# Gate logits in fp32 column tiles, one scan of the decay sums, values stationary in head pairs: a hybrid decoder layer on eight cores

## The chip, the cores and the metric

The kernel runs on the 8 cores of one Trainium2 chip. Each core makes one block of 128 of the 1024 tokens; nothing is exchanged between cores, so each of them projects the keys and values of the tokens that its own block may see. The metric is the device time of one execution in microseconds (us), of the slowest core. TensorE (PE) multiplies, ScalarE (ACT) and VectorE (DVE) move and transform, GpSimd (POOL) and SyncE (SP) issue most DMAs.

## The reference

```python
hn = rmsnorm(h, mix_pre_norm[i]);  z = hn @ w_in[i]
q, k, v, f_logit, g = jnp.split(z, [...], axis=-1)          # 8 heads of 64
log_f = jax.nn.log_sigmoid(f_logit + b_forget[i])
att = fox_attention(q, k, v, log_f)     # softmax(q k/8 + c[t] - c[s]), c = cumsum(log_f), causal
gm = chunked_spatial_gating(g, ...)     # gelu, norm per group, mixing over 128 positions
mixed = concat([rmsnorm(att, g_att), rmsnorm(gm, g_gm)])
h = h + rmsnorm(mixed @ w_out[i], mix_post_norm[i])
a, b = jnp.split(rmsnorm(h, ffn_pre_norm[i]) @ w_ffn_in[i], 2, axis=-1)
h = h + rmsnorm((silu(a) * b) @ w_ffn_out[i], ffn_post_norm[i])
h = h + sigmoid(rmsnorm(h) @ w_ple_gate[i]) * rmsnorm(p[i] @ w_ple[i], ple_norm[i])
```

One layer, 1024 tokens, 1024 channels, d_ff 2816, everything fp32.

## The kernel before

Every large product is made of three: each fp32 operand is split into a high part that TensorE's fast fp32 format holds and the low rest, and `products` (L431 to L433) multiplies high with high, low with high, high with low. The split of a weight unit (128 x 1024 numbers, two channel tiles of 128 x 512) is one ACT copy (high, L816) and one DVE subtraction (low, L1102) into one of four `w_split` slots. Units come in the order `STREAM` over SP's queue into `raw` slots, some of which are opened as tokens, keys and values are done with. Each engine runs its own hand-written list in order; semaphores with constant counts tie them.

The stages on PE, in order. **Keys**: over eight channel tiles k, `keys_of(k, ...)` for the banks of `K_PASSES[0]` as the tokens `x_t` arrive, ahead of it `forget(k - 1)` (L484, L486: the gate weights' high and low columns, 40 and 8 wide, against 512 tokens); then the other banks in two more passes, with `sum_by_token` (L495) and `spread_rstd` (L503) between. **Values** for all tokens, then gate values, queries and gates of the own block. On ACT and DVE meanwhile the gate logits become decay sums: bias, log-sigmoid, a scan on 8 partitions, written to `c_scratch`, from where POOL broadcasts one `bias` row per head to 128 partitions. There are five bias buffers, so the rows of heads 5 to 7 are loaded when a score has freed one.

**Attention** per head: `scores` (L601, L605), the sum with the bias and its minimum on DVE (L1241), the exponential on ACT (L929), `turn_probs` (L617: eight transposes into banks 4 and 5), the moves to SBUF by ACT (`move_first`, L936) and DVE (`move_second`, L1250), and `attend` (L626: eight matmuls of 64 columns, the transposed probabilities stationary). PE's list interleaves them: transposes of head n, scores of n + 2, attend of n - 1. ACT and DVE also split one weight unit after the moves of heads 1, 2, 3 and 5. Then **output**: four units for gm, a norm and four transposes for att (L632), four units for att, the embedding product (L685). **FFN**: eleven chunks with the hidden rows turned (L723) and multiplied out; **gate** and the last sum. Between the FFN and the gate stand 20 matmuls of no use (`warm`, L469), as do 45 at the start.

## Time and profile before

| | us |
|---|---|
| median of the shown runs | 304.0 (302.53 and 305.46) |
| the profiled execution | 301.62 |
| span of its slowest core, 7 | 299.9 |
| spans of the other cores | 292.7 to 299.1 |

The span goes from the first to the last instruction of a core. In the rows a busy time is a union over the instructions of an engine; "x" is how many. PEclk is the granted share of TensorE's 2.4 GHz. A fp32 matmul (not split) stands as two records.

### The profile page before, as it was taken

How to read it: one execution, taken by the hardware profiler on the slowest of the kernel's cores; microseconds unless marked ns; L12 is line 12 of the kernel's file. 1: busy time of each engine (PE TensorE's matmuls, PEld its weight loads, DVE VectorE, ACT ScalarE, POOL GpSimd, SP SyncE). 2: the span in 40 equal slices, each digit the busy share in tenths (PEclk: the TensorE clock that was granted, in tenths of full speed). 3: DMA queues.
4: the chain of work that ended last, by engine and by line, in shares of the span. 5: the costliest groups of instructions: out<-in, count | busy, mean ns of one | idle time of the engine just before them, and what ended most of it. 6: DMA issues, size and time to landing. Idle time of an engine off the chain costs nothing.

```text
span 299.9 us, 3808 instructions; the slowest of 8 cores (292.7 to 299.9 us)
## 1 busy us (share of the span) xinstructions
PE 283.7 (95%) x1407; PEld 230.1 (77%) x1407; DVE 208.3 (69%) x249; ACT 196.4 (65%) x265; POOL 15.2 (5%) x36
## 2 busy tenths in 40 slices
PE   6799999999999999999779999999999999998794
PEld 6477788888888888888669875778888888886574
...
GB/s 158 317 307 329 199 2 0 0 140 74 70 21 212 303 319 251 72 282 301 282 314 311 326 324 277 294 333 334 340 340 333 318 322 334 344 383 45 0 3 70
DMA packets 23474, 67.37 MB, mean 225 GB/s; under 512 B 2216, under 2 KB 7336, under 8 KB 23456
## 3 DMA queue, kind: packets, MB, share of 16 engines
...
q10 hardware_dynamic: 288, 0.52, 0.7%
q8 instruction: 11, 0.18, 0.3%
...
HBM read 66.56 MB, written 0.56 MB: 224 GB/s over the span
## 4 chain that ended last, share of the span: by engine, by line
PE 80%; DMA 9%; DVE 4%; ACT 4%; issue 2%; ACTq 0%; DVEq 0%
PE ps L431 22%; PE ps L433 22%; PE ps L432 22%; DMA bias<-c_scratch 6%; PE ps L626 3%; DMA head<-x_head 2%; PE ps L617 2%; PE ps L706 1%; PE ps L486 1%; PE ps L484 1%; PE ps L685 1%; ACT w_split L816 1%; PE ps L723 1%; PE ps L692 1%; PE ps L503 1%
## 5 line engine op out<-in xcount | busy, mean ns | idle before, releaser
L1102 DVE TENSOR_TENSOR w_split<-raw,w_split 128x1024 fp32r<-128x1024 f32 x34 | 40.8, 1220 | 27.4 <-ACT w_split L816 27.1
L1102 DVE TENSOR_TENSOR w_split<-raw_late,w_split 128x1024 fp32r<-128x1024 f32 x41 | 49.0, 1220 | 4.1 <-ACT w_split L816 3.3
L816 ACT ACTIVATE w_split<-raw 128x1024 fp32r<-128x1024 f32 x34 | 35.0, 1054 | 17.7 <-PE ps L433 17.4
L816 ACT ACTIVATE w_split<-raw_late 128x1024 fp32r<-128x1024 f32 x41 | 42.8, 1057 | 3.7 <-PE ps L433 3.0
L431 PE MATMUL ps<-w_split,h_t 128*128 128x512 f32 (+1 forms) x108 | 41.7, 386 | 0.6 <-DVE w_split L1102 0.6
L433 PE MATMUL ps<-w_split,h_t 128*128 128x512 f32 (+1 forms) x108 | 40.5, 375 | 0.0
L432 PE MATMUL ps<-w_split,h_t 128*128 128x512 f32 (+1 forms) x108 | 40.4, 374 | 0.0
L431 PE MATMUL ps<-w_split,xs 128*128 128x512 f32 x88 | 34.4, 390 | 0.0
L433 PE MATMUL ps<-w_split,xs 128*128 128x512 f32 x88 | 34.3, 389 | 0.0
L432 PE MATMUL ps<-w_split,xs 128*128 128x512 f32 x88 | 34.2, 389 | 0.0
L431 PE MATMUL ps<-xs,w_split 128*128 128x512 f32 x62 | 25.0, 403 | 0.1
L432 PE MATMUL ps<-xs,w_split 128*128 128x512 f32 x62 | 24.7, 398 | 0.0
L433 PE MATMUL ps<-xs,w_split 128*128 128x512 f32 x62 | 24.6, 397 | 0.0
L431 PEld LDWEIGHTS ps<-w_split,h_t 128*128 128x128 f32 x108 | 20.3, 188 | 4.8 <-issue 1.0
L1102 DVE TENSOR_TENSOR w_split<-raw_more,w_split 128x1024 fp32r<-128x1024 f32 x19 | 22.5, 1221 | 1.2 <-ACT w_split L816 0.9
L433 PEld LDWEIGHTS ps<-w_split,h_t 128*128 128x128 f32 x108 | 20.3, 188 | 3.7
L432 PEld LDWEIGHTS ps<-w_split,h_t 128*128 128x128 f32 x108 | 20.4, 189 | 3.1
L816 ACT ACTIVATE w_split<-raw_more 128x1024 fp32r<-128x1024 f32 x19 | 19.8, 1057 | 1.2 <-PE ps L433 1.2
L433 PEld LDWEIGHTS ps<-w_split,xs 128*128 128x128 f32 x88 | 16.5, 188 | 3.4
L431 PEld LDWEIGHTS ps<-w_split,xs 128*128 128x128 f32 x88 | 16.5, 188 | 3.4
L432 PEld LDWEIGHTS ps<-w_split,xs 128*128 128x128 f32 x88 | 16.5, 188 | 3.4
L431 PE MATMUL ps<-w_split,hid_t 128*128 128x512 f32 x44 | 17.4, 397 | 0.9 <-DVE hid_t L1349 0.9
...
## 6 DMA issues: line engine op xcount, KB each, us to landing
raw_late<-weights SPq DMA_DIRECT2D x44, 512.0 KB, 13.0
raw<-weights SPq DMA_DIRECT2D x34, 512.0 KB, 10.5
raw_more<-weights SPq DMA_DIRECT2D x20, 512.0 KB, 12.2
bias<-c_scratch POOLq DMA_DIRECT2D x8, 512.0 KB, 16.6
raw_late<-x_t SPq DMA_DIRECT2D x7, 512.0 KB, 13.1
raw_x<-weights SPq DMA_DIRECT2D x5, 512.0 KB, 17.4
...
ws<-ws_t POOLq DMA_DIRECT2D x1, 512.0 KB, 9.3
```

The source lines that it names most:

```text
L431: nc.tensor.matmul(bank, a_high, b_high, start=first, stop=False)
L432: nc.tensor.matmul(bank, a_low, b_high, start=False, stop=False)
L433: return nc.tensor.matmul(bank, a_high, b_low, start=False, stop=last)
L484: nc.tensor.matmul(rows[0:LOW_AT + HEADS], wf_split[:, k, :], xs[:, tok, 0, k, :], start=k == 0, stop=False, skip_group_check=True)
L486: mm = nc.tensor.matmul(rows[0:HEADS], wf_split[:, k, 0:HEADS], xs[:, tok, 1, k, :], start=False, stop=k == KT - 1, skip_group_check=True)
L503: mm = nc.tensor.matmul(ps[:, SUM_BANK + t // 4, t % 4 * P:(t % 4 + 1) * P], x_rstd[:, t:t + 1].broadcast_to([P, P]), ident[:, :], start=T ...
L617: mm = nc.tensor.transpose(ps[:, 4 + half, kb % 4 * P:(kb % 4 + 1) * P], probs[hd % 3][:, kb * P:(kb + 1) * P], ident[:, :])
L626: mm = nc.tensor.matmul(ps[:, 6, ch], probs_t[hd % 2][:, kb, :], values_sb[:, kb, ch], start=kb == 0, stop=kb == CHUNKS - 1)
L685: mm = nc.tensor.matmul(ps[:, 4 + c, :], p_raw[:, k, :], w[:, c * BANK:(c + 1) * BANK], start=k == 0, stop=k == 1)
L692: mm = nc.tensor.transpose(ps[:, bank, k * P:(k + 1) * P], src[:, (2 * q + k) * P:(2 * q + k + 1) * P], ident[:, :])
L816: ins = act.activation(as_slot(slot, w_split[SPLIT[n][0]][:, 0, :]), raw[slot], ACT.Copy)
L1102: ins = dve.tensor_tensor(as_slot(slot, w[:, 1, :]), raw[slot], as_slot(slot, w[:, 0, :].bitcast(fp32)), ALU.subtract)
```

## The change

1. The gate logits: the tokens as they arrive, unsplit, are multiplied with gain times gate weights (`wf_gained`, 32 columns, 8 of them used), four matmuls of 256 tokens per channel tile, each in its own 32 columns of the array and on its own 32 PSUM partitions. Everything up to the log-sigmoid then works on 128 partitions x 256; four small DMAs bring the quarters to one row per head for the scan.
2. Keys: five banks in the first pass, then one, then two, bank by bank in parts. From the second token tile on, weights come and are split in halves. The inverse root is spread through one bank in two halves.
3. The first high half of the weights is made by DVE; eight more warm-up matmuls wait for the first tokens.
4. POOL: `gain_mix`, `gain_post`, `gain_ffn_post` are issued behind the last bias row; reach and penalty rows later.
5. `attend` works on a pair of heads with the values stationary (64 columns each), alternating between the two halves of the array, and gives channels by queries. The row sums are inverted, spread over 64 partitions per head by matmul (`spread_sums`), and the squares are summed over channels by a matmul with ones (`sum_channels`). No transposes of att. `move_first` of heads 6 and 7 is DVE's.
6. End: the last output product bank by bank (`last_out`), 5 and 10 more warm-up matmuls behind waits, the root for the embedding after the last hidden high part, the first embedding product after two more weight splits.

```diff
@@ -34,12 +34,14 @@
 UNIT = 1024
 FF = 256
 FF_CHUNKS = D_FF // FF
-K_PASSES = (range(0, 4), range(4, 6), range(6, 8))
-F_BANK, SUM_BANK = 4, 6
+K_ORDER = (0, 1, 2, 3, 4, 5, 7, 6)
+K_PASSES = ((0, 1, 2, 3, 4), (5,), (7, 6))
...
@@ -405,14 +444,15 @@
 
                     pool.wait_ge(unit_used, V_DONE)
                     pool.dma_start(p_raw[:, :, :], p_t).then_inc(p_in, 16)
-                    pool.wait_ge(split_made, LAST_IN_X + 1)
-                    row(gain_mix, gains[G_MIX:G_MIX + 1, :], gain_mix_in)
-                    row(gain_post, gains[G_POST:G_POST + 1, :], gain_post_in)
-                    pool.wait_ge(unit_used, U_GU + 4)
-                    row(gain_ffn_post, gains[G_FFN_POST:G_FFN_POST + 1, :], gain_ffn_post_in)
+                    pool.memset(ones_wide[:, :], 1.0).then_inc(wide_made, 1)
                 if hd >= len(bias):
                     pool.wait_ge(scored, hd - len(bias) + 1)
                 row(bias[hd % len(bias)], c_scratch[hd:hd + 1, :], bias_in[hd % len(bias)])
+            pool.wait_ge(split_made, LAST_IN_X + 1)
+            row(gain_mix, gains[G_MIX:G_MIX + 1, D_ATT:D_MODEL], gain_mix_in)
+            row(gain_post, gains[G_POST:G_POST + 1, :], gain_post_in)
+            pool.wait_ge(unit_used, U_GU + 4)
+            row(gain_ffn_post, gains[G_FFN_POST:G_FFN_POST + 1, :], gain_ffn_post_in)
             pool.wait_ge(p_turned, 2 * HEADS)
             row(gain_ple, gains[G_PLE:G_PLE + 1, :], gain_ple_in)
 
@@ -471,6 +511,8 @@
 
             pe.wait_ge(consts_made, 8)
             warm(WARM_UP, 7)
+            pe.wait_ge(first_in[0], 16)
+            warm(FIRST_IN_WARM, 7)
 
 
 
...
-                    nc.tensor.matmul(rows[0:LOW_AT + HEADS], wf_split[:, k, :], xs[:, tok, 0, k, :],
-                                     start=k == 0, stop=False, skip_group_check=True)
-                    mm = nc.tensor.matmul(rows[0:HEADS], wf_split[:, k, 0:HEADS], xs[:, tok, 1, k, :],
-                                          start=False, stop=k == KT - 1, skip_group_check=True)
-                if k == KT - 1:
-                    mm.then_inc(f_done, 1)
+                for g in range(4):
+                    if k == 0:
+                        tokens = first_tokens(g // 2)[:, g % 2 * QUARTER:(g % 2 + 1) * QUARTER]
+                    else:
+                        tokens = raw[RAW[AT["x", k]][0]][:, g * QUARTER:(g + 1) * QUARTER]
+                    mm = nc.tensor.matmul(ps[ROWS * g:ROWS * (g + 1), F_BANK, 0:QUARTER], wf_gained[:, k, :], tokens,
+                                          start=k == 0, stop=k == KT - 1, skip_group_check=True, tile_position=(0, ROWS * g))
+                if k == 0:
+                    mm.then_inc(first_forgot, 1)
...
                 w, tok = w_split[0], slice(0, 4)
-                pe.wait_ge(first_high, 2)
+                pe.wait_ge(first_high, 1)
+                pe.wait_ge(first_w_high, 1)
                 for part in range(3):
-                    if part == 1:
-                        pe.wait_ge(first_split, 2)
+                    if part > 0:
+                        pe.wait_ge(first_split, part)
                     for b in (0, 2):
                         at = b // 2 * P
                         nc.tensor.matmul(ps[:, b, :].rearrange("p (c t) -> p c t", c=4),
-                                         w[:, (0, 1, 0)[part], at:at + P], xs[:, tok, (0, 0, 1)[part], 0, :],
+                                         w[:, (0, 0, 1)[part], at:at + P], xs[:, tok, (0, 1, 0)[part], 0, :],
                                          start=part == 0, stop=False)
 
             for k in range(KT):
...
+                pe.wait_ge(split_made, AT[("half", k) if k >= 2 else ("w", U_K)] + 1)
+                keys_of(k, w_split[k // 2], (1, 3, 4) if k == 0 else K_PASSES[0])
+
             for k in range(KT):
                 keys_of(k, w_split[k // 2], K_PASSES[1])
-                if k == 0:
-                    spread_rstd()
-
-            pe.wait_ge(rstd_row_ready, 1)
-            for k in range(KT):
-                mm = keys_of(k, w_split[k // 2], K_PASSES[2])
-                if k % 2 == 1:
-                    mm.then_inc(unit_used, 1)
+                if k == 1:
+                    sum_by_token()
+                if k == 4:
+                    spread_rstd(0)
+                if k == 6:
+                    spread_rstd(1)
+
+            for part in (range(0, 4), range(4, 6), range(6, 8)):
+                for b in K_PASSES[2]:
+                    if part[0] == 0:
+                        pe.wait_ge(*((rstd_row_ready, 2) if b == SPREAD_BANK else (f_scaled, 4)))
+                    for k in part:
+                        mm = keys_of(k, w_split[k // 2], (b,))
+                mm.then_inc(unit_used, len(part) // 2)
 
 
             for k in range(KT):
                 w = unit_ready(U_V + k // 2)
                 for t in range(CHUNKS):
                     if k == 0:
-                        pe.wait_ge(k_scaled, v_bank(t) + 1)
...
-            def attend(hd):
-                pe.wait_ge(p_first_moved, hd + 1)
-                pe.wait_ge(p_second_moved, hd + 1)
-                ch = slice(hd * HEAD_DIM, (hd + 1) * HEAD_DIM)
-                for kb in range(CHUNKS):
-                    mm = nc.tensor.matmul(ps[:, 6, ch], probs_t[hd % 2][:, kb, :], values_sb[:, kb, ch],
-                                          start=kb == 0, stop=kb == CHUNKS - 1)
+            def attend(pair, between=lambda: None):
+
+                for half in range(2):
+                    if half == 1:
+                        between()
+                    pe.wait_ge((p_first_moved, p_second_moved)[half], 2 * pair + 2)
+                    for kb in range(4 * half, 4 * half + 4):
+                        for a in range(2):
+                            hd = 2 * pair + a
+                            mm = nc.tensor.matmul(att_at(pair)[a * HEAD_DIM:(a + 1) * HEAD_DIM, :],
+                                                  values_sb[:, kb, hd * HEAD_DIM:(hd + 1) * HEAD_DIM], probs_t[a][:, kb, :],
+                                                  start=kb == 0, stop=kb == CHUNKS - 1)
                 mm.then_inc(pv_done, 1)
+
+            def spread_sums():
+
+                pe.wait_ge(sums_inverted, 1)
+                for hd in range(HEADS):
+                    pair, a = divmod(hd, 2)
+                    mm = nc.tensor.matmul(ps[a * HEAD_DIM:(a + 1) * HEAD_DIM, SUMS_BANK, pair * P:(pair + 1) * P],
+                                          row_inv[:, hd:hd + 1].broadcast_to([P, HEAD_DIM]), ident[:, :], start=True, stop=True)
+                mm.then_inc(sums_spread, 1)
+
+            def sum_channels():
+
+                pe.wait_ge(wide_made, 1)
+                for pair in range(PAIRS):
+                    pe.wait_ge(att_squared, 2 if pair == LAST else 1)
+                    mm = nc.tensor.matmul(ps[:, SQUARES_BANK, 0:P], ones_wide[:, :], att_square[:, pair, :],
+                                          start=pair == 0, stop=pair == LAST)
+                mm.then_inc(att_summed, 1)
...
-                if hd >= 1:
-                    attend(hd - 1)
-                if hd == HEADS - 1:
-                    pe.wait_ge(gm_ready, 1)
-                    turn(gv, 7, gm_turned)
-            attend(HEADS - 1)
+                if hd % 2 == 1 and hd < HEADS - 1:
+                    attend(hd // 2)
+
+            def turn_gm():
+                pe.wait_ge(gm_ready, 1)
+                turn(gv, 7, gm_turned)
+
+            spread_sums()
+            attend(LAST, turn_gm)
             pe.wait_ge(gm_split, 1)
             mixed_out(U_OUT_GM, 0, 0, mixed_rows(1))
+            sum_channels()
             mixed_out(U_OUT_GM + 1, 1, 0, mixed_rows(1))
 
             pe.wait_ge(scored, HEADS - 1)
             mixed_out(U_OUT_GM + 2, 0, 1, mixed_rows(1))
-            pe.wait_ge(att_ready, 1)
-            turn(att_gained, 1, att_turned)
             mixed_out(U_OUT_GM + 3, 1, 1, mixed_rows(1))
-            pe.wait_ge(att_split, 1)
             for c in range(2):
                 for n in range(2):
+                    pe.wait_ge(att_split, n + 1)
                     mixed_out(U_OUT_ATT + 2 * c + n, n, c, mixed_rows(0))
 
...
             warm(KEEP_WARM, H2_BANKS[3])
+            pe.wait_ge(y2_squared, 2)
+            warm(KEEP_WARM // 4, H2_BANKS[3])
+            pe.wait_ge(y2_rooted, 1)
+            warm(KEEP_WARM // 2, H2_BANKS[3])
             rows_first(y_gm, U_GATE, GATE_PARTS[0][0], H2_BANKS, h2_ready, h2_turned, h2_first_made, h2_split)
...
 
             exps(0)
             exps(1)
-            for n in range(HEADS):
+            for n in range(DVE_MOVES):
                 move_first(n)
...
                     root("gm", gm_squared, gm_rooted)
-                if n == 7:
-                    act.wait_ge(gm_turned, 1)
-                    act.activation(mix_t[1][:, 0, :, :], ps[:, 7, :].rearrange("p (k t) -> p k t", k=4), ACT.Copy
-                                   ).then_inc(gm_high, 1)
-
-            act.wait_ge(att_made, 1)
-            mean_square("att", att[:, :], junk[0][:, 0:D_ATT], D_ATT, att_squared)
-            root("att", att_squared, att_rooted)
-            high_units(U_OUT_ATT + 2)
-            act.wait_ge(att_turned, 1)
-            act.activation(mix_t[0][:, 0, :, :], ps[:, 1, :].rearrange("p (k t) -> p k t", k=4), ACT.Copy
-                           ).then_inc(att_high, 1)
+            act.wait_ge(sums_spread, 1)
+            act.activation(spread[:, :, :].rearrange("p k t -> p (k t)"), ps[:, SUMS_BANK, :], ACT.Copy
+                           ).then_inc(spread_ready, 1)
+            act.wait_ge(gm_turned, 1)
+            act.activation(mix_t[1][:, 0, :, :], ps[:, 7, :].rearrange("p (k t) -> p k t", k=4), ACT.Copy
+                           ).then_inc(gm_high, 1)
+
+            for n, pairs in enumerate((slice(0, LAST), slice(LAST, PAIRS))):
+                act.wait_ge(att_made, n + 1)
+                act.activation(att_square[:, pairs, :], att[:, pairs, :], ACT.Square, scale=D_ATT ** -0.5
+                               ).then_inc(att_squared, 1)
+            act.wait_ge(att_summed, 1)
+            act.activation(att_root[:, :], ps[:, SQUARES_BANK, 0:P], ACT.Sqrt, bias=eps[:, 0:1]).then_inc(att_rooted, 1)
+            high_units(U_OUT_ATT + 1)
+            for n in range(2):
+                pairs = slice(2 * n, 2 * n + 2)
+                act.wait_ge(att_ready, 2 * n + 2)
+                act.activation(mix_t[0][:, 0, pairs, :], att_gained[:, pairs, :], ACT.Copy).then_inc(att_high, 1)
             high_units(U_OUT_ATT + 4)
...
                 if j == 4:
                     act.wait_ge(h_squared, 1)
                     mean_square("e", ps[:, 4:6, :], junk[1][:, :].rearrange("p (b c) -> p b c", b=2), D_MODEL, e_squared)
-            root("e", e_squared, e_rooted)
             used(ffn_out(FF_CHUNKS - 2))
             hidden_high(FF_CHUNKS - 1)
+            root("e", e_squared, e_rooted)
             high_units(U_GATE + 2)
             for c in range(2):
...
+                                ).then_inc(p_first_moved, 1)
 
             score(0)
             score(1)
             for n in range(HEADS):
+                if n >= DVE_MOVES:
+                    move_first(n)
                 move_second(n)
+                if n == HEADS - 2:
+                    dve.wait_ge(exped, HEADS)
+                    dve.reciprocal(row_inv[:, :], row_sum[:, :]).then_inc(sums_inverted, 1)
                 if n + 2 < HEADS:
                     score(n + 2)
                 if n in OUT_GM_STEPS:
```

How the lists move. POOL's list around the bias rows of heads 5 to 7 (the numbers in the names are buffers), before:

```order
L407 DMA p_raw<-p_t 128x256 [waits unit_used]
L365 DMA gain_mix<-gains 128x1024 [waits split_made]
L365 DMA gain_post<-gains 128x1024
L365 DMA gain_ffn_post<-gains 128x1024 [waits unit_used]
L365 DMA bias_96<-c_scratch 128x1024 [waits scored]
L365 DMA bias_97<-c_scratch 128x1024 [waits scored]
L365 DMA bias_98<-c_scratch 128x1024 [waits scored]
```

and after:

```order
L446 DMA p_raw<-p_t 128x256 [waits unit_used]
L447 MEMSET ones_wide 128x128
L398 DMA bias_98<-c_scratch 128x1024 [waits scored]
L398 DMA bias_99<-c_scratch 128x1024 [waits scored]
L398 DMA bias_100<-c_scratch 128x1024 [waits scored]
L398 DMA gain_mix<-gains 128x512 [waits split_made]
L398 DMA gain_post<-gains 128x1024
L398 DMA gain_ffn_post<-gains 128x1024 [waits unit_used]
```

The three gain rows stand behind the three bias rows, and `gain_mix` is half as long. PE's list from the transposes of head 1 to the first `attend`, before:

```order
L617 MATMUL ps<-ident,probs_94 128x128 [waits p_first_moved,exped]
L617 MATMUL ps<-ident,probs_94 128x128 x3
L617 MATMUL ps<-ident,probs_94 128x128 [waits p_second_moved]
L617 MATMUL ps<-ident,probs_94 128x128 x3
L601 MATMUL ps<-keys_72,q_high 128x512 [waits scored]
L605 MATMUL ps<-keys_72,q_low 128x512
L601 MATMUL ps<-keys_72,q_high 128x512
L603 MATMUL ps<-causal_bf,ident_bf 128x128
L605 MATMUL ps<-keys_72,q_low 128x512
L626 MATMUL ps<-values_sb,probs_t_103 128x64 [waits p_second_moved,p_first_moved]
L626 MATMUL ps<-values_sb,probs_t_103 128x64 x7
```

and after, where the buffers of both heads of the pair are read:

```order
L669 MATMUL ps<-ident,probs_96 128x128 [waits p_first_moved,exped]
L669 MATMUL ps<-ident,probs_96 128x128 x3
L669 MATMUL ps<-ident,probs_96 128x128 [waits p_second_moved]
L669 MATMUL ps<-ident,probs_96 128x128 x3
L653 MATMUL ps<-keys_72,q_high 128x512 [waits scored]
L657 MATMUL ps<-keys_72,q_low 128x512
L653 MATMUL ps<-keys_72,q_high 128x512
L655 MATMUL ps<-causal_bf,ident_bf 128x128
L657 MATMUL ps<-keys_72,q_low 128x512
L682 MATMUL ps<-probs_t_105,values_sb 64x128 [waits p_first_moved]
L682 MATMUL ps<-probs_t_106,values_sb 64x128
```

`attend` now takes turns between the heads, waits for both moves of head 1, and no longer stands behind head 1's scores with data of head 0 alone. PE's list at the gates between the first and the second key tile, before:

```order
L432 MATMUL ps<-xs,w_split_49 128x512
L433 MATMUL ps<-xs,w_split_49 128x512
L484 MATMUL ps<-xs,wf_split 40x512
L486 MATMUL ps<-xs,wf_split 8x512
L484 MATMUL ps<-xs,wf_split 40x512
L486 MATMUL ps<-xs,wf_split 8x512
L431 MATMUL ps<-xs,w_split_50 128x512 [waits split_made]
```

and at the same kind of place, one tile on, after:

```order
L472 MATMUL ps<-xs,w_split_50 128x512
L473 MATMUL ps<-xs,w_split_50 128x512
L528 MATMUL ps<-raw_late_59,wf_gained 32x256 x4
L471 MATMUL ps<-xs,w_split_50 128x512 [waits split_made]
L472 MATMUL ps<-xs,w_split_50 128x512
```

Four matmuls of 512 tokens become four of 256, on tokens that were not split.

## Rows read from the trace of the kernel before

**Rows 1.** which engines are busy in the whole span (page, part 1)

```profile
PE 283.7 (95%) x1407; PEld 230.1 (77%) x1407; DVE 208.3 (69%) x249; ACT 196.4 (65%) x265; POOL 15.2 (5%) x36
```

**Rows 2.** windows of core 7: busy by engine, clock, DMA share, GB/s

```profile
11.00:14.50 3.50, 3.36 (x9) 2.13 (x8) 2.46 (x3) 3.50 (x5) 0.00 (x0) 0.52 1.03 317
66.30:127.10 60.80, 60.80 (x273) 50.40 (x273) 29.92 (x32) 35.03 (x40) 4.75 (x9) 1.00 0.59 167
127.10:147.90 20.80, 20.80 (x156) 17.99 (x154) 13.20 (x20) 13.66 (x22) 2.11 (x4) 1.00 1.00 277
147.90:152.10 4.20, 0.01 (x2) 0.03 (x1) 3.14 (x5) 1.72 (x3) 0.00 (x0) 0.86 1.00 324
152.10:167.60 15.50, 15.50 (x98) 14.79 (x99) 6.93 (x11) 7.17 (x11) 0.53 (x1) 0.71 1.00 336
183.60:278.90 95.30, 94.36 (x423) 75.84 (x424) 85.05 (x95) 79.49 (x103) 0.00 (x0) 1.00 0.90 302
```

**Rows 3.** timeline of PE in the old gates: start us, us, engine line op

```profile
18.01 0.40 PE L484 MATMUL ps<-xs,wf_split 128*40 128x512 f32 x1
18.24 0.40 PE L486 MATMUL ps<-xs,wf_split 128*8 128x512 f32 x1
...
18.94 0.39 PE L431 MATMUL ps<-xs,w_split 128*128 128x512 f32 x1
```

**Rows 4.** pieces of the chain that ended last: start us, us, what

```profile
161.00 1.87 PE ps L626 x16
...
179.44 3.43 PE ps L685 x8
```

**Rows 5.** timeline around the second head's moves; idle before in brackets

```profile
133.39 1.23 DVE L1241 CUSTOM_DVE_ANT_0 probs<-ps,bias 128x1024 f32<-128x1024 f32 x1 [0.47 <-PE ps L605]
...
134.66 1.15 ACT L929 ACTIVATE probs<-probs,neg_max 128x1024 f32<-128x1024 f32 x1 [2.00 <-DVE neg_max L1241]
...
135.01 1.22 PE L626 MATMUL ps<-values_sb,probs_t 128*128 128x64 f32 x10
...
135.81 0.58 ACT L936 ACTIVATE probs_t<-ps 128x512 f32<-128x512 f32 x1
135.87 0.68 DVE L1250 COPY probs_t<-ps 128x512 f32<-128x512 f32 x1
```

**Rows 6.** timeline around the bias row of head 5

```profile
125.63 0.53 POOL L365 DMA_DIRECT2D gain_mix<-gains  x1 [14.76 <-DVE w_split L1102]
...
130.00 0.53 POOL L365 DMA_DIRECT2D bias<-c_scratch  x1 [1.90 <-DVE neg_max L1241]
...
148.96 1.22 DVE L1241 CUSTOM_DVE_ANT_0 probs<-ps,bias 128x1024 f32<-128x1024 f32 x1 [6.66 <-DMA bias<-c_scratch]
...
152.10 0.45 PE L617 MATMUL ps<-ident,probs 128*128 128x128 f32 x1 [4.19 <-ACT probs_t L936]
```

**Rows 7.** DMA issues of the span: KB each, us to landing

```profile
gain_mix<-gains POOLq DMA_DIRECT2D x1, 512.0 KB, 11.2
```

**Rows 8.** core 0: its span, PE after its gap, and the clock behind it

```profile
core 0 of [0, 1, 2, 3, 4, 5, 6, 7], span 292.7 us
...
146.77 1.16 PE L617 MATMUL ps<-ident,probs 128*128 128x128 f32 x8 [1.50 <-ACT probs_t L936]
...
147.50:151.00 3.50, 3.50 (x16) 2.79 (x14) 1.29 (x4) 2.67 (x4) 0.00 (x0) 0.52 0.96 294
```

**Rows 9.** DMA issues from 243.4 to 243.6 us

```profile
raw_late<-weights SPq DMA_DIRECT2D x1, 512.0 KB, 17.4
```

**Rows 10.** timeline of the end of the FFN and of the gate

```profile
269.64 2.12 ACT L816 ACTIVATE w_split<-raw_late 128x1024 fp32r<-128x1024 f32 x2
...
272.56 1.28 ACT L832 ACT_TABLE_LOAD   x1
...
275.88 0.51 PE L431 MATMUL ps<-w_split,hid_t 128*128 128x512 f32 x1 [0.87 <-DVE hid_t L1349]
...
289.75 0.36 PE L431 MATMUL ps<-w_split,h_t 128*128 128x256 f32 x1 [0.56 <-DVE w_split L1102]
```

336 lines of the change are left out of this document (204 added, 132 removed).

## The prediction

> **What bounds the kernel now.** I read the page first, then the windows by stage, then the chain and the timeline where TensorE has gaps. TensorE is busy 95% of the span [rows 1], and from the first key matmul at 11.6 us to 147.9 us it never stops; the values and queries stage shows 60.80 us of work in a 60.80 us window, at full clock [rows 2]. So a matmul saved or added before the attention stage moves the end by its own length. The first exception is the attention stage. TensorE stands still for 4.2 us and then works 15.5 us at a mean granted clock of 0.71 [rows 2]. The timeline names the cause: the score of head 5 on DVE waited 6.66 us for a bias row from DMA, and the probabilities of that head reached TensorE 4.19 us late [rows 6]. The bias row was issued at 130.00 us on the POOL queue, behind three gain rows of the same size, the first at 125.63 us [rows 6]. Without the stand and the half clock the 40.5 us from first score to first output unit (20.8 + 4.2 + 15.5) would be about 20.8 + 15.5 x 0.71 = 31.8 us. The second exception is the end, with waits of 0.87 and 0.56 us [rows 10]. In the FFN the weights' DMA queue is 90% busy at 302 GB/s while TensorE works 94.4 of 95.3 us [rows 2].
>
> All sums are for the slowest core, 7, span 299.9 us, whose execution took 301.62 us; the shown runs were 302.53 and 305.46 (median 304.0). Core 0 needed 292.7 us for the same program, with a gap of 1.50 us in place of 4.19 [rows 8].
>
> **The change part by part.**
>
> *Start.* DVE gets the high half of the first weights, one more 128x512 copy (0.68 us by the row at 135.87 [rows 5]), partly before the tokens are there: +0.3 us until the low parts are split. Eight warm-up matmuls now follow the arrival of the tokens, so the stretch before the first keys has less idle time. In 11.0 to 14.5 us the clock was 0.52 on core 7 [rows 2]; kept at 2.4 GHz instead of 1.2, the six or so matmuls there take about half: -1.3 us (bounds -1.7 and 0). The key products are the same 192 matmuls in another order of banks, so they cost nothing by themselves.
>
> *Gates.* Before, each of 8 steps over the channels issues four narrow matmuls (40 and 8 columns wide) at one per 0.23 us, since 18.01 to 18.94 is 0.93 us [rows 3]: 8 x 0.93 = 7.4 us, all on TensorE and so all on the path. After, each step issues four fp32 matmuls of 256 tokens in four column tiles. A fp32 matmul of 512 columns is two records of 0.43 us each, from 8 records in 3.43 us [rows 4], so one of 256 is two records of 0.215. No row of before shows two column tiles at work together. One after the other they cost 8 x 0.215 = 1.72 us a step, 13.8 in all (+6.4 us); all four together 0.43, 3.4 in all (-4.0). I take the case between: matmuls start one after another as the program has them [rows 3], so the second record of a tile has to wait for its first, and the next tile's first record can run beside it, and four tiles take five record times, 1.07 us, 8.6 us in all: **+1.2 us**. The copy of the low row and the wait of pass 1 on it go; TensorE had no gap there, so that is worth nothing. The statistics and the spreading of the inverse root keep their 8 + 8 matmuls. The new waits (spreading through one bank in two halves) lie behind 9 and 6 key matmuls; +0.2 us.
>
> The Trainium skill, TensorEngine Tiling, section Tiling Modes, Key Properties, says that changing the tiling mode drains the engine. The rows of the old gates bear on that: their stationary sides are 40 and 8 columns wide, between 128-wide ones, and every start is still 0.23 us after the last [rows 3]; the trace does not agree there. By that rule the sum would be 4 us higher (a rival, below).
>
> *Decay sums.* The gate logits of the four quarters are handled by 128-row instructions and moved by four DMAs to one row per head. The chain runs beside the 60.8 us of values and queries [rows 2], at whose end the bias rows are first wanted; a few us of DMA in POOL's queue ahead of the bias loads are covered by that, and would cost their own length without it. 0.
>
> *Bias rows.* The three gain rows are moved behind the last bias row. The first late bias then starts with nothing of its queue ahead. The row at the head of that queue before took 11.2 us to land [rows 7], so I put it at about 138 to 141, with the next two at roughly 144 and 149, wanted at 143.6, 148.5 and 150.5. The stand of 4.2 us and the half clock behind it go: up to -8.6 us. What is late next is below. gain_mix (now half as large) is wanted only after head 7, near 157; it lands by about 151.
>
> *Attend.* Before: 8 matmuls a head with the probabilities stationary, 1.87 us [rows 4], 3.74 a pair. After: 16 matmuls a pair, 64 columns of values stationary, 128 queries moving, fp32, so 32 records of 0.107 us; one after another 3.5 us, two tiles at a time 1.75 us. The same argument as above gives exactly two at a time when the heads alternate, and I take 1.75. But the order changes: attend for a pair now stands right behind the scores that follow the odd head's transposes, and waits for the moves of that odd head. In the trace the odd head's moves of pair 0 start at 135.81 and 135.87 and last 0.58 and 0.68 us, because ACT first does the exponential of head 2 (134.66, 1.15 us), which waited for the score at 133.39. TensorE is free at 135.0, where attend of head 0 now starts [rows 5], and would wait until 136.5: 1.55 us. Carrying the same durations through (score 1.3, exponential 1.35 with its read, unit split 1.05 on ACT and 1.22 on DVE ahead of the move, all in the order of the program) I get waits of 2.5 us in pair 1 and 1.65 us in pair 2. The pairs then take 7.2, 8.1 and 7.3 us against 7.35 for two heads before: what the tiles save, the new waits take. The last pair, with both moves on DVE, the spread of the row sums (0.9 us), attend, the turn of gm and the wait for its split, takes 6.9 us. First score to first output unit: 4.0 to the first transposes, 1.95 + 1.9, then 1.55 + 1.75, 8.15, 7.3 and 6.9: 33.5 us for the 40.5. **-7.0 us.** These waits bring half clock: on core 0 a gap of 1.50 us was followed by 3.5 us at 0.52 [rows 8]. Three such gaps would be at most 3 x 1.7; much of it falls where TensorE waits anyway: **+2.0 us** (0 to 5).
>
> *Norm.* Between output units TensorE does four more 128x128 fp32 matmuls (0.9 us) and no longer the four transposes of att (0.45); the unit for att is split on DVE after the four gain products: +0.3. In all **+0.7 us**.
>
> *End.* The square root's table load (1.28 us at 272.56) moves behind the high half of the last hidden chunk, which TensorE waited for 0.87 us [rows 10]: -0.65. The last output product goes bank by bank, so that the first half's square starts one group of 3 matmuls earlier: -0.35. The embedding product moves behind two weight splits, and the wait of 0.56 us [rows 10] goes: -0.5. Cover for it: emb is not wanted before the gate, 5 us later. **-1.5 us.**
>
> *Weights' stock.* A faster TensorE eats weights sooner. A unit issued in 243.4 to 243.6 landed 17.4 us later, near 260.9 [rows 9], and ACT took it as the second of the pair at 269.64, so at 270.7 [rows 10]. That is the smallest stock, 9.8 us. The saving after 127 us is about 6 us, below 9.8, so this cover holds; what TensorE saves there beyond 9.8 us would be waited for.
>
> **Sum:** +0.3 - 1.3 + 1.2 + 0.2 - 7.0 + 2.0 + 0.7 - 1.5 = -5.4 us, 296.2 on the profiled execution. The two shown runs are 0.9 and 3.8 us above it; the stall that goes away is what differs between cores by the most, so I take off a little more from the median than from this execution: **297.0 us**.
>
> **The rivals.** *All four gate tiles run at once.* For it: nothing in the trace forbids it. Gates cost 3.4 us: 4.0 - (-1.2) = 5.2 less, near 292. *Waits take the place of the stall.* The pair waits and half clock cost 3 to 5 us more than my walk; for it: ACT's exponential and move follow each other without a pause [rows 5], and one gap already brought half clock [rows 8]; 300 to 302. Here belongs also that the bias is late again since the weights' queue shares the DMA engines: 2 to 4 us. *The tiles do not overlap.* Place: gates and attend. Gates +6.4 instead of +1.2, attends 3.5 instead of 1.75 in four pairs, of which the waits hide about half: -7.0 becomes +0.6. Then 304 + 0.3 - 1.3 + 6.4 + 0.2 + 0.6 + 0.7 - 1.5 = 309.4 us, slower than before. It passes the kernel before once two tiles in a step take over about 1.7 times as long as one. Against it: only that they are programmed to other columns.
>
> The Trainium skill, TensorE: Matmul & The Clock Gate, Part 3, says that column tiles run concurrently, by which alone the gates would come out as in the first rival, near 292 us; no row here shows two tiles together.
>
> *A change of tile width empties the pipeline.* A matmul lasts 0.39 to 0.40 us at a step of 0.23 [rows 3]; 0.16 us for each of 26 changes of width (16 in the gates, 10 in the attention stage) is 4 us, 301 us. Against it stand rows 3, where the old narrow matmuls pay nothing. This is the rule of the Trainium skill, TensorEngine Tiling, cited above.
>
> **How the numbers follow.** Forecast 0.42 (295 to 299); four at once 0.18; more waits or a late bias 0.23; width changes 0.05; no overlap 0.12. The range 291.5 to 304 leaves out the last case and little else. 2% is 6.1 us, about what a measurement of this kernel can tell from no change; faster than 297.9 is two thirds of the forecast's case, all of the second and little of the third: 0.50. Slower than 310.1 is part of the last case: 0.07.
>
> **What would show it.** Right: gates near 1.1 us a step in the timeline; no DMA bias wait on DVE; attend near 1.75 us a pair with a gap of 1.5 to 2.5 us ahead of the first three; first output unit 33 to 36 us after the first score; waits on weights near zero. Wrong: attend at 3.5 us, gates at 1.7 us, or weights' splits waiting for DMA near 260 us.

## The result, and the profile after

The changed kernel takes **293.27 us** (median of 11 runs, 291.38 to 294.63), the kernel before 301.87 in the 10 runs beside it; the ratio is 0.9714, 95% interval 0.9678 to 0.9749, so 8.6 us less. In some executions the cores of a die run longer at a lower granted clock; the ratios are of the executions without that. The profiled execution took 292.94 us, its slowest core, 3, a span of 291.1 us; the others 287.7 to 291.0. Before, the cores lay between 292.7 and 299.9. The slowest core (span, mean clock):

```profile
core 3: 291.1 us, clock 0.991
```

The marks along PE's timeline on that core (start us, us, engine, line, operation): the first gate matmul, the first value product, the first score, the first output unit for gm, the first for att, the warm-up behind the FFN, the last matmul.

```profile
13.22 0.41 PE L528 MATMUL ps<-head,wf_gained 128*32 128x256 f32 x2
...
63.27 0.39 PE L471 MATMUL ps<-w_split,xs 128*128 128x512 f32 x1
...
124.02 0.40 PE L653 MATMUL ps<-keys,q_high 128*128 128x512 f32 x1
...
158.61 0.50 PE L471 MATMUL ps<-w_split,gm_t 128*128 128x512 f32 x1 [0.39 <-DVE gm_t L1407]
...
165.91 0.47 PE L471 MATMUL ps<-w_split,att_t 128*128 128x512 f32 x1 [0.66 <-DVE w_split L1213]
...
270.21 0.29 PE L509 MATMUL ps<-ident_bf 128*128 128x128 bf16 x2
...
286.06 0.28 PE L473 MATMUL ps<-w_split,h_t 128*128 128x256 f32 x1
```

The same marks on core 7 of the kernel before, and what was predicted for the stretch between them:

| stretch | before | after | change | predicted |
|---|---|---|---|---|
| start to first gate matmul | 14.28 | 13.22 | -1.06 | +0.3 - 1.3 |
| to first value product | 52.06 | 50.05 | -2.01 | +1.2 + 0.2 |
| values and queries, to first score | 60.78 | 60.75 | -0.03 | 0 |
| attention, to first output unit | 40.35 | 34.59 | -5.76 | -7.0 + 2.0 |
| to first att unit | 6.24 | 7.30 | +1.06 | +0.7 |
| att units to the end of the span | 126.19 | 125.2 | -1.0 | -1.5 |
| span | 299.9 | 291.1 | -8.8 | -5.4 |

The first two rows have to be read together. The first pass over the keys has five banks now instead of four, so 15 key matmuls stand ahead of the first gate matmul and not 12, and the next stretch holds three fewer. Three of them are 0.69 us (one per 0.23 us). Like for like the start is 1.75 us shorter and the stretch of keys and gates 1.32 us. In the latter TensorE loses 0.26 us at one place that is new, the wait for the second half of the spread inverse root: its matmul starts 0.05 us behind the end of ACT's copy.

```profile
51.60 0.60 ACT L961 ACTIVATE rstd_row<-ps 128x512 f32<-128x512 f32 x1 [1.67 <-PE ps L548]
...
52.25 0.50 PE L471 MATMUL ps<-xs,w_split 128*128 128x512 f32 x1
```

The windows that answer to [rows 2] (us; busy and count of PE, PEld, DVE, ACT, POOL; clock, DMA share, GB/s):

```profile
11.00:14.50 3.50, 3.50 (x20) 2.35 (x21) 2.01 (x2) 2.62 (x3) 0.00 (x0) 1.00 1.00 309
63.30:124.00 60.70, 60.70 (x273) 50.34 (x272) 33.87 (x39) 35.66 (x44) 5.88 (x12) 1.00 0.63 176
124.00:142.30 18.30, 15.14 (x131) 12.08 (x132) 14.70 (x23) 13.95 (x24) 3.15 (x6) 1.00 0.99 286
142.30:145.70 3.40, 3.40 (x27) 3.07 (x24) 1.09 (x1) 1.56 (x3) 0.00 (x0) 0.51 1.01 158
145.70:158.60 12.90, 10.79 (x119) 8.53 (x118) 9.79 (x17) 6.98 (x11) 0.53 (x1) 1.00 0.98 326
177.90:270.40 92.50, 92.35 (x419) 74.78 (x418) 84.04 (x93) 78.70 (x99) 0.00 (x0) 1.00 0.97 322
```

The stretch that ran at 0.52 on core 7 at the start is at full clock here. The stand of 4.20 us with 15.5 us at 0.71 behind it has shrunk to 3.40 us at 0.51, and the stretches beside it hold idle time that was not there before: 15.14 us of work in 18.3, 10.79 in 12.9. The next rows say where it lies: ACT's work ahead of the first attend, and PE at the first three attends, with the idle time before each in brackets.

```profile
131.57 1.15 ACT L1026 ACTIVATE probs<-probs,neg_max 128x1024 f32<-128x1024 f32 x1 [2.00 <-DVE neg_max L1358]
132.72 0.57 ACT L1033 ACTIVATE probs_t<-ps 128x512 f32<-128x512 f32 x1
...
133.35 1.97 PE L682 MATMUL ps<-probs_t,values_sb 128*64 128x128 f32 x32 [1.26 <-ACT probs_t L1033]
...
141.24 2.65 PE L682 MATMUL ps<-probs_t,values_sb 128*64 128x128 f32 x32 [1.90 <-ACT probs_t L1033]
...
150.12 1.97 PE L682 MATMUL ps<-probs_t,values_sb 128*64 128x128 f32 x32 [1.29 <-ACT probs_t L1033]
```

**The new waits are the predicted ones**: 1.26, 1.90 and 1.29 us where 1.55, 2.5 and 1.65 stood in the walk, each for a move that ACT does behind the exponential of a later head (131.57, then 132.72), as in [rows 5]; at the second, the square of gm (0.6 us) stands ahead of the move too. All eight cores have them to 0.01 us. An attend of a pair takes 1.90 us from its first matmul to the next transpose (133.35 to 135.25), predicted 1.75. Behind the second wait five of the eight cores have 3.4 us of half clock; they take 34.6 us from first score to first output unit, the other three 33.0.

The bias row of head 5, issued (POOL) and used (DVE), against [rows 6]. It is issued 2.9 us behind the first score in both kernels, since POOL waits for that score in both; what changed is how long it takes to land. Nothing of its queue is ahead of it, and DVE has no wait for it.

```profile
126.92 0.53 POOL L398 DMA_DIRECT2D bias<-c_scratch  x1 [18.91 <-DVE neg_max L1358]
...
140.47 1.22 DVE L1358 CUSTOM_DVE_ANT_0 probs<-ps,bias 128x1024 f32<-128x1024 f32 x1
```

Its DMA issue on core 7 of the kernel before and on core 3 here (KB, us to landing):

```profile
bias<-c_scratch POOLq DMA_DIRECT2D x1, 512.0 KB, 18.9
...
bias<-c_scratch POOLq DMA_DIRECT2D x1, 512.0 KB, 11.2
```

Over the eight cores it took 16.2 to 20.5 us before and takes 7.5 to 11.6 here.

Last the gates, a step of four column tiles between key products, against [rows 3]:

```profile
17.10 0.39 PE L473 MATMUL ps<-xs,w_split 128*128 128x512 f32 x1
17.42 0.64 PE L528 MATMUL ps<-raw_late,wf_gained 128*32 128x256 f32 x8
17.99 0.50 PE L471 MATMUL ps<-xs,w_split 128*128 128x512 f32 x1
18.33 0.39 PE L472 MATMUL ps<-xs,w_split 128*128 128x512 f32 x1
```

From 17.10 to 18.33 us are 1.23 us where two steps of 0.23 would do: the gates cost **0.78 us a step**, not 1.07. The eight records inside start in two groups of four, 0.007 us apart within a group and 0.22 us from group to group: all four tiles work at once.

### The profile page after: what moved, and what is told of

It reads as the page before. It is cut to its first block, busy times and chain, and to the rows that moved or that the text cites. A ratio compares the mean times of both kernels' runs of the same rounds, so it can differ in the third digit from the quotient of the medians.

```text
span 291.1 us, 3981 instructions; the slowest of 8 cores (287.7 to 291.1 us)
## 1 busy us (share of the span) xinstructions
PE 275.6 (95%) x1482; PEld 218.9 (75%) x1482; DVE 211.2 (73%) x262; ACT 193.4 (66%) x266; POOL 17.2 (6%) x41
## 4 chain that ended last, share of the span: by engine, by line
PE 82%; DVE 8%; issue 4%; ACT 3%; DMA 2%; DVEq 0%; ACTq 0%
PE ps L471 23%; PE ps L473 22%; PE ps L472 22%; DVE w_split L1213 3%; PE ps L682 3%; DMA head<-x_head 2%; PE ps L669 2%; PE ps L528 2%; PE ps L783 1%; PE ps L762 1%; PE ps L657 1%; PE ps L800 1%; PE ps L653 1%; PE ps L769 1%; DVE y_post L1530 1%
## 5 line engine op out<-in xcount | busy, mean ns | idle before, releaser
L1213 DVE TENSOR_TENSOR w_split<-raw,w_split 128x1024 fp32r<-128x1024 f32 x31 | 37.2, 1221 | 22.8 <-ACT w_split L911 22.5
L911 ACT ACTIVATE w_split<-raw 128x1024 fp32r<-128x1024 f32 x31 | 32.0, 1055 | 17.2 <-PE ps L473 17.1
```

The source lines that it names most:

```text
L911: ins = act.activation(as_slot(slot, w_split[SPLIT[n][0]][:, 0, :]), raw[slot], ACT.Copy)
L1213: ins = dve.tensor_tensor(as_slot(slot, w[:, 1, :]), raw[slot], as_slot(slot, w[:, 0, :].bitcast(fp32)), ALU.subtract)
```

## The experiments

Each ran beside the kernel before on the same chip; ratios are to that, with 95% intervals.

### 1. Bias rows first, alone, in the kernel before

```diff
-                    pool.wait_ge(split_made, LAST_IN_X + 1)
-                    row(gain_mix, gains[G_MIX:G_MIX + 1, :], gain_mix_in)
-                    row(gain_post, gains[G_POST:G_POST + 1, :], gain_post_in)
-                    pool.wait_ge(unit_used, U_GU + 4)
-                    row(gain_ffn_post, gains[G_FFN_POST:G_FFN_POST + 1, :], gain_ffn_post_in)
                 if hd >= len(bias):
                     pool.wait_ge(scored, hd - len(bias) + 1)
                 row(bias[hd % len(bias)], c_scratch[hd:hd + 1, :], bias_in[hd % len(bias)])
+            # the same five lines, behind the loop over the heads
```

> The kernel before with the three gain rows issued behind the last bias row, and nothing else. My theory (the stand in the attention stage comes from the order of POOL's queue): DVE's wait of 6.66 us for the bias row goes, first score to first output unit falls from 40.35 us to 32 to 34, and the time from about 302 to 294 to 297 (ratio 0.97 to 0.985), that is most of what the whole change gave. Rival (the DMA engines are full then anyway, so the bias row is late in either order): the wait stays at 3 us or more, ratio 0.99 to 1.00. In that case the pairs of attend or the gates must have given the 8.6 us.

Measured: 294.39 us, ratio **0.975** (0.968 to 0.982). On core 1, the slowest, the timeline has the score of head 5 on DVE and PE's only wait over 0.3 us in the stage, and the window is the stage (columns as above):

```profile
142.21 1.23 DVE L1241 CUSTOM_DVE_ANT_0 probs<-ps,bias 128x1024 f32<-128x1024 f32 x1 [0.38 <-PE ps L605]
...
154.30 1.06 PE L617 MATMUL ps<-ident,probs 128*128 128x128 f32 x8 [0.58 <-ACT probs_t L936]
```

```profile
126.60:159.10 32.50, 31.92 (x254) 28.79 (x253) 23.71 (x35) 22.60 (x37) 3.67 (x7) 1.00 0.99 273
```

The wait of 6.66 us in [rows 6] has become 0.38 us, and that for PE, and all eight cores take 32.4 us from first score to first output unit (35.7 to 40.35 before). The row of head 5 lands 7.4 to 12.1 us after its issue. So five moved lines, three DMA issues and their two waits, give about 7.6 of the 8.6 us (5.4 to 9.7 by the interval), and all the rest of the change nets about 1 us. They also show what the old attention stage takes without the stand: 32.4 us, **less than the 33.0 or 34.6 of the changed kernel**.

### 2. The old order of POOL's rows in the changed kernel

```diff
+                    # the two waits and three gain rows (gain_mix half as long), ahead of bias rows 5 to 7
                 row(bias[hd % len(bias)], c_scratch[hd:hd + 1, :], bias_in[hd % len(bias)])
-            # the same five lines
```

> The changed kernel with the three gain rows issued ahead of the bias rows of heads 5 to 7, as before. My theory: the bias row of head 5 lands 3 to 6 us later, past 140.5 us where the score wants it, DVE and then TensorE wait 2 to 5 us for it, some cores get half clock behind that, and the time rises by 3 to 6 us, ratio to the kernel before 0.98 to 0.99. Rival (the order is worth nothing once the rest is changed): within 0.5 us of the changed kernel.

Measured: 297.65 us, ratio 0.980 (0.974 to 0.987) where the changed kernel has 0.971 (0.968 to 0.975): about 2.7 us lost, with intervals that just touch, so the time shows the direction and the trace the cause. On the slowest core DVE waits 4.48 us for the bias row and PE 2.87 us:

```profile
145.56 1.22 DVE L1358 CUSTOM_DVE_ANT_0 probs<-ps,bias 128x1024 f32<-128x1024 f32 x1 [4.48 <-DMA bias<-c_scratch]
...
148.69 1.06 PE L669 MATMUL ps<-ident,probs 128*128 128x128 f32 x8 [2.87 <-ACT probs_t L1033]
```

The same cause seen from the other side: the row of head 5 takes 15.2 to 18.1 us to land, against 7.5 to 11.6 with the bias rows first. DVE's wait is 2.2 us shorter than the 6.66 us of [rows 6]. On this core the row lands 0.8 us sooner after its issue (18.1 for 18.9), and the score wants it 1.3 us later (13.6 us after the issue for 12.3), as TensorE has by then waited 1.26 us at the first attend. The cores take 33.0 to 36.1 us for the stage.

### 3. Four gate matmuls on one column tile

```diff
-  ps[ROWS * g:ROWS * (g + 1), ...], tile_position=(0, ROWS * g)
+  at = 0 if 2 <= k <= 5 else g
+  ps[ROWS * at:ROWS * (at + 1), ...], tile_position=(0, ROWS * at)
```

> The changed kernel with all four gate matmuls of the channel tiles 2 to 5 on the same 32 columns of the array and the same PSUM rows (the gate logits are then another sum, the work is the same). Theory drawn from the trace after (four column tiles work at once: eight records of 256 columns take 0.43 us, and each visit to the gates costs some 0.34 us more): each of these four steps takes 0.78 + 3 x 0.43 = 2.07 us instead of 0.78, +5.2 us in all. Theory of the prediction (a tile's second record waits for its first, the next tile's runs beside it, 5 record times): +2.6 us. Rival (column tiles do not overlap, an fp32 matmul of 256 tokens is simply cheap): no change.

This kernel adds three quarters of the gate logits of four channel tiles into the wrong rows, so it serves for its time alone. Measured, from the profile (spans 292.6 to 296.2 us against 287.7 to 291.1): PE at two of the four steps.

```profile
21.57 1.91 PE L529 MATMUL ps<-raw_late,wf_gained 128*32 128x256 f32 x8
...
27.04 1.91 PE L529 MATMUL ps<-raw_late,wf_gained 128*32 128x256 f32 x8
```

A step with its key products takes 5.47 us (21.57 to 27.04) where it took 4.20: +1.27 each, +5.1 in all, and the first score is 5.1 us later. Four tiles at once, then, and not the five record times of the prediction.

### 4. Attend head by head

```diff
-                    for kb in range(4 * half, 4 * half + 4):
-                        for a in range(2):
+                    for a in range(2):
+                        for kb in range(4 * half, 4 * half + 4):
```

> The changed kernel with the eight matmuls of each half of attend ordered head by head instead of alternating. My theory (two column tiles overlap only when neighbouring matmuls are on different ones): an attend takes about 3.4 us instead of 1.9, all of it on the path for four pairs, so +4 to +6.5 us. Rival (the overlap does not need the alternation, or attend is cheap for another reason): within 0.5 us of the changed kernel.

Measured: 295.48 us, ratio 0.9767 (0.9723 to 0.9811), and the stage 2.3 us longer on every core (35.3 and 36.9). One attend:

```profile
133.43 2.57 PE L682 MATMUL ps<-probs_t,values_sb 128*64 128x128 f32 x32 [1.26 <-ACT probs_t L1033]
```

2.57 us for 1.97: the alternation is worth 0.6 us a pair. I had expected 3.4 us an attend and +4 to +6.5 us in all, and was too high: the records show that the second head's first ones start beside the last of the first head's (133.919 and 133.914 us), so even this order overlaps in part.

### 5. Two channel tiles of gates in one visit

```diff
-                else:
-                    forget(k - 1)
+                elif k == 1:
+                    forget(0)
+                elif k % 2 == 1:
+                    forget(k - 2)
+                    forget(k - 1)
```

> The changed kernel with the gates of two channel tiles done in one visit (four visits in the first pass instead of seven). My theory (the four column tiles work at once, and each change between 32-wide and 128-wide stationary sides costs some 0.34 us a visit there and back): three visits less, first key product to first value product 1.0 us shorter, about 1 us less in all. Rival (the 0.34 us is not paid per visit but per matmul, or is only in the records): no change in that stage.

Measured: 291.69 us, ratio 0.9637 (0.9589 to 0.9686). The intervals overlap with the changed kernel's, so the stage has to show it. First gate matmul to first value product is 48.98 to 49.01 us on five cores (49.3 on the others) where it was 50.04 to 50.07 on five (50.2 to 51.2 on the others): **-1.07 for three visits**, 0.36 each. A double step:

```profile
19.35 1.07 PE L528 MATMUL ps<-raw_late,wf_gained 128*32 128x256 f32 x16
20.35 0.50 PE L471 MATMUL ps<-xs,w_split 128*128 128x512 f32 x1
```

So a visit to the 32-wide tiles costs, for entering and leaving, nearly as much as the 0.43 us of work in a step.

### 6. Weight of the first att unit split ahead of the norm

```diff
+            high_units(U_OUT_ATT + 1)
             act.wait_ge(att_summed, 1)
...
-            high_units(U_OUT_ATT + 1)
...
-            low_units(U_OUT_ATT)
+            low_units(U_OUT_ATT + 1)
```

> The changed kernel with the weight unit of the first att output split ahead of the root of the norm, on ACT and DVE, both idle there for 2 to 3 us. My theory (the wait of 0.66 us ahead of the first att unit is DVE's split of that weight unit, queued behind the norm): the wait goes, first gm unit to first att unit falls from 7.30 to about 6.65 us, 0.65 us less in all. Rival (att's own split then ends 0.8 us later and TensorE waits for that): 0 to 0.3 us less.

Measured: 292.52 us, ratio 0.967 (0.962 to 0.973), no difference to the changed kernel that this can tell. First gm unit to first att unit falls to 6.51 us (-0.8), and the stretch behind it grows from 5.54 to 6.54 (+1.0):

```profile
163.79 0.48 PE L471 MATMUL ps<-w_split,att_t 128*128 128x512 f32 x1
...
166.15 0.47 PE L471 MATMUL ps<-w_split,att_t 128*128 128x512 f32 x1 [0.71 <-DVE w_split L1213]
```

The first att unit no longer waits, the second waits 0.71 us instead: DVE's queue there (reciprocal, four gain products, two splits of att, three of weights) is busy from 161.22 us on but for 0.52 us in which it waits for ACT, and the order of these two lists only chooses who waits. The rival was right: the two stretches together are 0.2 us longer, not shorter.

### 7. No warm-up behind the tokens

```diff
-WARM_UP, FIRST_IN_WARM, KEEP_WARM = 45, 8, 20
+WARM_UP, FIRST_IN_WARM, KEEP_WARM = 45, 0, 20
```

> The changed kernel without the eight warm-up matmuls behind the arrival of the tokens. Theory of the prediction (they keep TensorE's clock from falling to half on the cores whose first weights arrive late): on some cores the granted clock is about half in 11 to 14.5 us again and their first score comes 0.7 to 1.7 us later; time +0.5 to +1.5 us. Rival (the new order of the first split keeps the clock by itself): no core shows half clock there, and the time is the same within 0.3 us.

Measured: 292.98 us, ratio 0.969 (0.964 to 0.974); no core has half clock between 8 and 20 us. The warm-ups are not what keeps the clock. In the kernel before and in experiment 1 together, 6 of 16 cores had 3.4 us at 0.5 of full clock between 8.6 and 14.4 us; in the twelve profiles of kernels with the new front, 2 of 96 (from 13.6 and 14 us on).

### 8. Moves of the odd heads first

```diff
 # ACT; on DVE move_second(n + 1) comes right behind score(n + 2), ahead of the other work
             for n in range(DVE_MOVES):
-                move_first(n)
+                if n % 2 == 0:
+                    move_first(n)
                 if n in OUT_GM_STEPS:
                     high_units(U_OUT_GM + OUT_GM_STEPS.index(n) + 1)
+                if n % 2 == 0:
+                    move_first(n + 1)
                 if n + 2 < HEADS:
                     exps(n + 2)
```

> The changed kernel with the moves of the odd heads 1, 3 and 5 ahead of the next exponential on ACT (and of gm's squares), and ahead of gm's two operations and of the weight split of head 2 on DVE. My theory (TensorE's waits of 1.26, 1.90 and 1.29 us ahead of the first three attends are ACT doing the exponential of a later head first): each wait falls to under 0.5 us, the half clock that five of eight cores show behind the second one goes, and first score to first output unit falls from 33.0 (34.6 on the five) to 29.5 to 31 us; time 289 to 291. Rival (the later head's exponential comes later in return and the transposes behind it wait as long as attend did): the waits only change place, 293.

Measured: 289.55 us, ratio **0.956** (0.950 to 0.962); the profiled execution is the longest of the four, 292.79 us, the others took 288.57 to 290.5. On core 0 the attends start without a wait, and 29.3 us go from first score to first output unit:

```profile
130.01 1.97 PE L682 MATMUL ps<-probs_t,values_sb 128*64 128x128 f32 x32
...
134.51 1.06 PE L669 MATMUL ps<-ident,probs 128*128 128x128 f32 x8 [0.43 <-ACT probs_t L1033]
...
136.56 1.97 PE L682 MATMUL ps<-probs_t,values_sb 128*64 128x128 f32 x32
...
142.54 1.97 PE L682 MATMUL ps<-probs_t,values_sb 128*64 128x128 f32 x32
```

Three other cores take 29.3 as well, but three take 29.8 to 30.4, where DVE waits 1.0 to 1.6 us for the last bias row, and core 1, the slowest, 34.39. There DVE waits 3.02 us for it and PE for DVE (timeline), the clock falls to half (window), and that row takes 15.8 us to land (DMA issues: KB, us to landing):

```profile
147.75 1.23 DVE L1361 CUSTOM_DVE_ANT_0 probs<-ps,bias 128x1024 f32<-128x1024 f32 x1 [3.02 <-DMA bias<-c_scratch]
...
150.87 1.94 PE L669 MATMUL ps<-ident,probs 128*128 128x128 f32 x8 [3.24 <-DVE probs_t L1376]
```

```profile
149.70:156.50 6.80, 5.63 (x41) 5.00 (x42) 4.49 (x9) 2.74 (x5) 0.53 (x1) 0.50 1.02 363
```

```profile
bias<-c_scratch POOLq DMA_DIRECT2D x1, 512.0 KB, 15.8
```

On core 0 it took 11.4. Once more a saving has moved the bound to the next bias row. (One more core had half clock at 13.6 us, with the warm-ups in place.)

### 9. Weights held back until the last bias row is issued

```diff
                 elif slot >= KEY_SLOT:
+                    sp.wait_ge(scored, 4)
                     sp.wait_ge(scores_done, slot - KEY_SLOT + 1)
```

> The kernel with the odd heads' moves first, and in addition SP's weight loads into the key slots (units from 30 on) wait until the scores of head 3 are done on DVE, when the last bias row is being issued. In the run before, the bias row of head 7 landed 15.8 us after its issue and one core of eight stood 3.24 us for it, with 6.8 us of half clock behind it. My theory (it shares the DMA engines with the weights issued just ahead of it): it lands 4 us or more earlier, no core waits for a bias row, all cores take 29.3 to 30.5 us from first score to first output unit, time 287 to 289. Rival (the lateness comes from the rows ahead of it on POOL's own queue): it lands as late as before, and one or more cores still wait 1 to 3 us. The cost to watch: weights landing later, with waits of TensorE on a split in the FFN.

Measured: 307.2 us against 320.24 for the kernel before, ratio 0.9598 (0.9554 to 0.9642). This run, the next and number 11 came on a chip that granted 0.81 of full clock for some 120 to 145 us of the span, so only the ratio and the stages at full clock can be read. Of these, the attention stage took **29.28 to 29.46 us on all eight cores**, and the last bias row landed 8.9 to 11.3 us after its issue (11.4 to 15.8 in experiment 8). The ratio is no better than experiment 8's, and the clock was low ahead of the stage, so this run alone does not show what the held loads are worth.

### 10. The parts together, twice

The edits of experiments 5, 8 and 9 in one kernel.

> The changed kernel with the odd heads' moves first, the gates of two channel tiles in one visit, and the weight loads held back until the last bias row is issued. By the sums of the single runs (3.3 to 5 us for the moves, 1.0 for the gates, up to 1 for the held loads) 285 to 288 us, ratio to the kernel before 0.945 to 0.955. If the gains of the two parts do not add because the weights run short, 289 to 291.

Measured: 306.61 us against 320.24, ratio 0.9575 (0.9543 to 0.9608), 13.6 us less.

> The same kernel as in the run before (moves of the odd heads first, gates of two channel tiles in one visit, weight loads held back until the last bias row), since there the chip granted 0.81 of full clock in long stretches to both kernels, the kernel before took 320 us, and the two were 13.6 us apart. If the chip grants the full clock, my theory gives 286 to 288 us, first score to first output unit 29.3 us on all cores, ratio 0.945 to 0.955; if the gain depended on the lower clock, 289 or more. At a mean clock of about 0.91 again, it should be 12 to 14 us ahead of the kernel before once more.

Measured, on a chip at full clock: **286.96 us** (median of 6, 286.6 to 289.31) against 304.03, ratio **0.9476** (0.9425 to 0.9526). The span and clock of the slowest and the fastest core, then PE's two waits over 0.4 us in the stage on core 0, then the last bias row of core 3 (KB, us to landing):

```profile
core 0: 284.8 us, clock 0.997
core 1: 282.7 us, clock 1.000
```

```profile
135.51 1.06 PE L673 MATMUL ps<-ident,probs 128*128 128x128 f32 x8 [0.43 <-ACT probs_t L1037]
...
147.26 1.16 PE L673 MATMUL ps<-ident,probs 128*128 128x128 f32 x8 [0.73 <-DVE probs_t L1380]
```

```profile
bias<-c_scratch POOLq DMA_DIRECT2D x1, 512.0 KB, 12.3
```

All eight cores take 29.3 us for the stage, and their spans differ by 2.1 us, where they differed by 7.2 in the kernel before. The last bias row landed after 9.0 to 13.0 us, at full clock, and DVE waited at most 0.2 us for it on any core; that agrees with experiment 9, though no run at full clock has the held loads as its one difference. The kernel beats the changed one by 6 to 7 us with some fifteen lines.

### 11. Both embedding products earlier on DVE

```diff
+            embedding(0)
             low_units(U_GATE + 2)
...
+                if q == 2:
+                    embedding(1)
...
-            low_units(U_GATE + 6)
-            embedding(0)
...
-            embedding(1)
```

> The changed kernel with both embedding products on DVE moved to places where DVE was idle, behind the root of the embedding norm and behind the second split of the turned rows. The changed kernel needs 4.72 to 4.87 us from TensorE's last matmul to the end of the span where the kernel before needed 4.17. Theory 1 (ACT's last high half, table load and gate set the end: DVE's last chain of products starts when ACT's first gate half is done, at 285.13 us, and runs 3.4 us): the end does not move, first look and median within 0.3 us of the changed kernel. Theory 2 (the second embedding product, 0.75 us on DVE just ahead of that chain, sets the start of it): 0.5 to 0.75 us less from the last matmul to the end.

Measured: ratio 0.9797 (0.975 to 0.984), 313.69 us, on the chip at lower clock, so the time alone says little; that the ratio is above the changed kernel's 0.9714 stays unexplained. From the last matmul to the end of the span it needs 4.75 to 5.29 us, not less than the changed kernel's 4.72 to 4.87: taking 0.75 us off DVE did nothing, which speaks for theory 1 (that stretch is at the same pace as in the changed kernel: 15.85 us from the warm-up to the last matmul in both). These rows of the changed kernel show why: DVE's product (285.16) starts when ACT's gate half (284.44, 0.69 us) is done.

```profile
284.44 0.69 ACT L1164 ACTIVATE y_post<-ps,stats 128x512 f32<-128x512 f32 x1
285.16 0.43 DVE L1530 TENSOR_TENSOR y_post<-y_post,emb 128x256 f32<-128x256 f32 x1
```

## Why the prediction held, and where it did not

**The bias rows: right.** The stand and the half clock behind it came from three rows of POOL's queue. Experiment 1 removes it by that edit alone, experiment 2 brings part of it back by that edit alone. Not shown is whether their place in POOL's queue did it or their 1.5 MB on the DMA engines at that time, since each edit moves both; experiment 9, where weights of another queue are held back and the last row lands sooner, speaks for a part of the second. In the changed kernel the row of head 5 landed 138.1 us into the span, where 138 to 141 was said.

**Attend: right in kind, close in size.** The terms -7.0 and +2.0 make -5.0; measured -5.76. The terms of the walk were each a little long: waits of 4.45 us for 5.7, half clock 1.6 us on five cores for 2.0. "What the tiles save, the new waits take" held, and more strictly than written. The prediction's own numbers said so, 31.8 us for the old stage without stand and half clock and 33.5 us for the walk, but it put both into one term. Experiment 1 puts the old stage at 32.4 us, so the new one as built costs 0.5 to 2.2 us over it, and the norm behind it 1.06 us more. Only with the moves reordered (29.3 us) does the stage gain 3.1 us, 2.1 with the norm. The runs do not separate the new attend from the spreading of the sums, which is part of the new stage.

**The gates: wrong, and the largest miss.** The step was "the second record of a tile has to wait for its first, and the next tile's first record can run beside it, and four tiles take five record times", +1.2 us, with +0.2 for new waits. Like for like the stretch became 1.32 us shorter. All four tiles run at once (0.43 us a step, experiment 3), which was the first rival, and each visit costs 0.34 to 0.36 us besides (experiment 5), which was the fourth. Eight steps at 0.43 and seven visits at 0.35 are 5.9 us for the old 7.5, so -1.6, and the new wait gives back the 0.26 us shown above. Both rivals were given alone, and neither time (292, 301) allowed for the other. The error came from reading an order of issue as an order of work: the records of before show one tile only.

The Trainium skill, TensorE: Matmul & The Clock Gate, Part 3, says that column tiles run concurrently; the trace agrees, with four first records within 0.02 us. The Trainium skill, TensorEngine Tiling, section Tiling Modes, says that a change of the tiling mode drains the engine; experiment 5 agrees with 0.36 us a visit. The prediction read [rows 3] as speaking against it. But the old 40 and 8 wide matmuls name no `tile_position` in the program and the new ones do, so those rows need not show a change of mode at all; no run here tests that.

**The start: near in sum, wrong in cause.** Like for like -1.75 for -1.0, of which 1.7 us is what 3.5 us at 0.52 of the clock cost. It is a gain of the cores that had the half clock: the earliest first gate matmul of any core is at 10.64 us before and 11.20 us after, 0.1 us sooner like for like. That the plain difference is -1.06 is luck, as three more key matmuls stand in it; and the first key matmuls of core 7 start at 9.23 us and not, as the prediction has it, at 11.6. I had put the gain down to the eight warm-ups, and without them the time is the same (experiment 7). What keeps the clock is not settled: the new order of the first split, or the arrival of the data.

**The norm: +1.06 for +0.7.** The step gave 0.3 us to att's split and left out that the weights of the first att unit stand behind the norm in DVE's queue, 0.66 us; experiment 6 moves that wait and does not remove it.

**The end: -1.0 for -1.5.** The waits of 0.87 and 0.56 us went; from the first att unit to the warm-up it is 0.74 us shorter, from there to the last matmul 0.85. But from the last matmul to the end it is 0.59 us longer: TensorE came nearer to a chain of table load, gate and last products on ACT and DVE that was late next. The step named no cover for this; experiment 11 is the one run on it.

**Weights' stock: right.** The smallest time from landing to ACT's split in the FFN fell from 9.8 to 6.84 us, and PE has no wait there over 0.3 us.

The total was forecast at -5.4 and came to -8.8 on the slowest core. Of the 3.4 us between them the gates give 2.8, the start 0.75 and the attention stage 0.76, and the norm and the end take back 0.9. The median lies in the stated range, at 293.27 for 297.0, but nearer to the first rival's 292 than to the forecast. Of these 3.7 us 2.1 come from the baseline: the two shown runs had a median of 304.0, the ten beside the changed kernel 301.87.
